# GpSimd makes the low half of each weight slab in four operations of 512 columns instead of one of 2048

### What is the reference?

```python
proj = u @ w_in[l]                              # 1024 x 5120, then attention, conv, gates
x = x + merged @ w_o[l]
h = rms_norm(x, norm2_g[l]) @ w_mlp_in[l]       # 1024 x 4096
x = x + jnp.square(jax.nn.relu(h)) @ w_mlp_out[l]
...
gate, up = jnp.split(x @ w_in, 2, axis=-1)      # four such networks, 2816 wide
return (jax.nn.silu(gate) * up) @ w_out
...
r = xr @ w_rkv[0]; k = xk @ w_rkv[1]; v = xv @ w_rkv[2]     # RWKV-7 time mixing, then its scan
```

### What does the change do?

The subtraction of a whole slab becomes four subtractions of 512 columns each, and only the last of them raises the semaphore. Where a slab was subtracted in two halves, each half becomes two operations; the waits and the drain stay where they were.

```diff
             def lo(n, s):
 
                 pool.wait_ge(S["hi_made"], n + 1)
-                tt(w_lo[:, s, :], w_raw[:, s, :], w_hi[:, s, :].bitcast(F32), ALU.subtract).then_inc(S["lo_made"], 1)
+                for a in range(0, SLAB, 512):
+                    inst = tt(w_lo[:, s, a:a + 512], w_raw[:, s, a:a + 512], w_hi[:, s, a:a + 512].bitcast(F32), ALU.subtract)
+                inst.then_inc(S["lo_made"], 1)
...
                 pool.wait_ge(S["hi_half"], count)
-                tt(w_lo[:, 1, 0:1024], w_raw[:, 1, 0:1024], w_hi[:, 1, 0:1024].bitcast(F32), ALU.subtract)
-                pool.wait_ge(S["hi_made"], n + 1)
-                tt(w_lo[:, 1, 1024:2048], w_raw[:, 1, 1024:2048], w_hi[:, 1, 1024:2048].bitcast(F32), ALU.subtract)
+                for a in range(0, SLAB, 512):
+                    if a == 1024:
+                        pool.wait_ge(S["hi_made"], n + 1)
+                    tt(w_lo[:, 1, a:a + 512], w_raw[:, 1, a:a + 512], w_hi[:, 1, a:a + 512].bitcast(F32), ALU.subtract)
                 pool.drain()
```

### What did one profiled run look like?

How to read it: one execution, slowest core, us unless ns; L and a number is a source line. 1 busy time by engine, 2 the same in 40 slices (tenths; PEclk the granted TensorE clock), 3 DMA queues, 4 the chain that set the end, 5 groups by cost and what they waited for, 6 DMA issues and landing times.

```text
span 3104.9 us, 46104 instructions
## 1 busy us (share of the span) xinstructions
PE 2972.8 (96%) x19286; PEld 2360.7 (76%) x19286; DVE 1041.9 (34%) x1521; ACT 949.4 (31%) x1100; POOL 1263.3 (41%) x443
## 2 busy tenths in 40 slices
PE   7999999999999988899899999999999999999998
PEld 6768778887888865668787788876888867678886
DVE  4441242223212136535553412126211155431213
ACT  3243232223222226633342322223222236422222
POOL 4353434444344442223332444444444447434443
PEclk9999999999999998999999999999999999999999
DMA  4202222222222222341201222231222220122222
GB/s 179 95 28 95 92 85 95 95 95 83 94 95 95 95 81 79 151 147 41 64 27 63 74 92 93 94 107 68 95 95 95 95 85 28 68 73 92 94 93 81
DMA packets 42703, 271.63 MB, mean 87 GB/s; under 512 B 4752, under 2 KB 4880, under 8 KB 12720
## 3 DMA queue, kind: packets, MB, share of 16 engines
q1 hardware_dynamic: 39312, 252.64, 22.8%
q10 hardware_dynamic: 3232, 16.65, 1.4%
HBM read 254.59 MB, written 14.68 MB: 87 GB/s over the span
## 4 chain that ended last, share of the span: by engine, by line
issue 59%; PE 20%; POOL 18%; DVE 3%; DVEq 0%; POOLq 0%; ACT 0%; ACTq 0%
POOL w_lo L538 16%; PE ps L844 7%; PE ps L670 3%; PE ps L672 3%; PE ps L671 3%; POOL ybuf L611 1%; PE ps L757 1%; PE ps L797 1%; PE ps L734 1%; POOL x_res L638 1%; DVE work L1596 0%; PE ps L829 0%; PE ps L816 0%; PE ps L764 0%; DVE work L1679 0%
## 5 line engine op out<-in xcount | busy, mean ns | idle before, releaser
L538 POOL TENSOR_TENSOR w_lo<-w_raw,w_hi 128x2048 fp32r<-128x2048 f32 x220 | 1024.5, 4657 | 1532.0 <-ACT w_hi L1160 1523.1
L670 PE MATMUL ps<-act_hi,w_hi 128*128 128x512 f32 x2240 | 894.0, 399 | 39.5 <-DVE act_lo L1624 22.2
L671 PE MATMUL ps<-act_lo,w_hi 128*128 128x512 f32 x2240 | 886.9, 396 | 0.0
L672 PE MATMUL ps<-act_hi,w_lo 128*128 128x512 f32 x2240 | 886.8, 396 | 0.0
L1160 ACT CAST w_hi<-w_raw 128x2048 fp32r<-128x2048 f32 x219 | 417.4, 1906 | 1043.4 <-PE ps L672 1017.6
L670 PEld LDWEIGHTS ps<-act_hi,w_hi 128*128 128x128 f32 x2240 | 423.7, 189 | 153.7 <-issue 24.1
L672 PEld LDWEIGHTS ps<-act_hi,w_lo 128*128 128x128 f32 x2240 | 423.8, 189 | 99.9
L671 PEld LDWEIGHTS ps<-act_lo,w_hi 128*128 128x128 f32 x2240 | 424.1, 189 | 99.3 <-issue 1.7
L670 PE MATMUL ps<-hid_hi,w_hi 128*128 128x512 f32 x1184 | 469.4, 396 | 5.5 <-POOL w_lo L538 4.3
L672 PE MATMUL ps<-hid_hi,w_lo 128*128 128x512 f32 x1184 | 467.1, 394 | 0.0
L671 PE MATMUL ps<-hid_lo,w_hi 128*128 128x512 f32 x1120 | 441.9, 395 | 0.0
(11 more groups left out here) (260 smaller groups left out, 2459.1 us busy)
## 6 DMA issues: line engine op xcount, KB each, us to landing
w_raw<-stream SPq DMA_DIRECT2D x224, 1024.0 KB, 4.8
spill<-work ACTq DMA_DIRECT2D x3, 2048.0 KB, 7.5
scratch<-spill SPq DMA_DIRECT2D x24, 256.0 KB, 3.9
work<-bias_in SPq DMA_DIRECT2D x1, 3072.0 KB, 18.7
work<-spill SPq DMA_DIRECT2D x12, 256.0 KB, 3.2
x_res<-x_in SPq DMA_DIRECT2D x2, 1024.0 KB, 7.9
spill<-work ACTq DMA_DIRECT2D x2, 1024.0 KB, 3.9
spill<-area ACTq DMA_DIRECT2D x1, 2048.0 KB, 9.7
```

The costliest lines, as they stand in the source:

```text
L538: tt(w_lo[:, s, :], w_raw[:, s, :], w_hi[:, s, :].bitcast(F32), ALU.subtract).then_inc(S["lo_made"], 1)
L670: mm(out, wh, hi[:, k, :], start=(k == 0) if begin is None else begin, stop=False)
L671: mm(out, wh, lo[:, k, :], start=False, stop=False)
L672: return mm(out, wl, hi[:, k, :], start=False, stop=end)
```

### How fast was the old version?

| | before |
|---|---|
| median of 3 runs | 3112.61 us (3112.45 to 3115.02) |
| the profiled execution's own time | 3106.72 us |
| its span | 3104.9 us |
| TensorE matmul busy | 2972.8 us (96%) |
| VectorE busy | 1041.9 us (34%) |
| ScalarE busy | 949.4 us (31%) |
| GpSimd busy | 1263.3 us (41%), 443 instructions |
| GpSimd, `w_lo` subtraction of 2048 columns | 220 times, 1024.5 us, 4657 ns each |
| ScalarE, `w_hi` cast of 2048 columns | 219 times, 417.4 us, 1906 ns each |
| mean granted clock of TensorE | 0.976 |

### What was expected?

The prediction took TensorE, busy 96% of the span, to bound the kernel. Twelve waits times 0.27 us gave 3.2 us, 3.5 with two slabs at the last place; 3112.6 + 3.5 = 3116 us, range 3112 to 3121.

### What happened to the run time?

Run time stayed within half a per cent, down by 0.45%.

The change made the kernel faster: 3094.86 us median (3088.15 to 3103.45, 17 runs) against 3110.11 us for the kernel before on the same chips (3099.01 to 3119.13, 17 runs). The ratio is 0.9955 with a 95% interval of 0.9943 to 0.9966, so 14 us. The profiled execution took 3093.16 us (span 3091.4 us, granted clock 0.978); that of before 3106.72 us (span 3104.9 us, 0.976).

A forecast was written before the change was run, and what follows sets the result against it.

The forecast's parts named there:

- Nothing is removed from the path: Whole kernel: TensorE's instructions, the casts and the loads stay, so no time was credited against the 3.5 us added.
- the places where TensorE waits on GpSimd's semaphore: Lines 670 and 1082: all waits for the low half come to only 19 us; faster had chance 0.04.
- The extra per slab: Subtraction of a slab on GpSimd: three more operations cost 0.27 us, taken between readings of 0.24 and 0.34.
- operations of other shapes: Whole slab 4.62 us against a half 2.35 gave 0.24 us; 512-column operations of 1.27 us, starting 1.23 apart, gave 0.34.
- the twelve places where TensorE waited for the low half: Eleven waits at line 670 and one at line 1082, where alone the 0.27 us counts: 3.2 us.
- the mechanism of the prediction: Each added operation has a fixed cost; it lengthens the kernel only where TensorE waits for the low half.
- the last of them, counted twice in its sum: The last waiting place has two slabs back to back, raising the sum from 3.2 to 3.5 us.
- The way to a slower kernel: Short subtractions beside VectorE: 0.5 us more on each of four operations at twelve places, about 3140 us; slower had chance 0.19.
- The statement that VectorE works little while most subtractions run: At the twelve waiting places: VectorE works little during most of these subtractions, so the 3140 us case is unlikely for all.

### Why was the prediction wrong?

It forecast 3116 us (3112 to 3121), 3.5 us slower than before, with a chance of 0.04 for faster. The kernel became 14 us faster (ratio 0.9955, 0.9943 to 0.9966).

**What caused the gain.** VectorE stood still behind GpSimd's long subtraction. At the norms it adds squares with both operands in SBUF; beside a subtraction of 2048 columns such an addition of 1.22 us took 4.90 us, and with subtractions of 512 columns 1.58 us. TensorE waits for these sums at the end of a norm: before the change three times for 11.0 us in all, after it not at all. Much of the gain then came through TensorE's clock. Behind the third network TensorE was idle for 4.34 us, within which its granted clock fell to 0.5 (1.2 GHz of 2.4), and the next 24 small matmuls took 5.28 us; without that wait they took 2.84 us. Over the norms behind the first three networks 13.9 us were saved, 4.5 us of them idle time of TensorE and 9.4 us busy time of the same matmuls.

With short operations in only the 52 slabs at the norms, the start and the mixing of the RWKV inputs, the kernel took 0.9941 of the time before (0.9919 to 0.9962); with short ones in the other 172 slabs alone, 1.0006 (0.9989 to 1.0023). With every operation left long, but one per norm moved behind VectorE's additions, it took 0.9959 (0.9942 to 0.9977). By the traces the gain is 4.6 us at the norm behind the first network, 2.6 us in the mixing, 4.3 us behind the second network and 3.4 us behind the third, 14.9 us in all. In the mixing the held instruction is a scalar-tensor-tensor one with two operands in SBUF: 0.74 us alone, up to 5.05 us before and up to 1.79 us after.

The Trainium skill, page "SBUF — State Buffer", section "Who interferes with whom", has a rule for this pair: a VectorE instruction with two SBUF inputs contends with a GpSimd instruction that reads SBUF, one with at most one SBUF input does not unless it is in a two-port mode, and the shared pair of ports that they contend for is an exclusive lock. The traces agree: 4.90 us for the addition with two SBUF operands, 0.69 us for the one with a PSUM operand beside the same subtraction. The page also counts tensor-scalar operations in a two-port mode among those that can contend; the four scalings of the identity took 3.91 us instead of 0.88 beside GpSimd, which agrees, though no run shows the mode they ran in.

**The step that failed** is "Nothing is removed from the path: TensorE's instructions, the casts and the loads stay". The list left out VectorE's instructions at the norms, which are on the path and hold GpSimd's time inside them. It also took the time of TensorE's matmuls as given by their number, and 9.5 us of it went (2972.8 to 2963.3 us for the same 19286). The prediction looked for GpSimd's influence only in the places where TensorE waits on GpSimd's semaphore, 19 us in all, and took that as the most that could be won. A stop of this kind is busy time of the stopped engine. What would have shown it was the spread of durations: the same 128x1024 addition at 1.22 and at 4.90 us, and a mean of 1.83 us for the 36 of them.

**The size of the cost** was too low as well. The extra per slab was put at 0.27 us from operations of other shapes, and it is 0.42 us (5.04 against 4.62). Of the twelve places where TensorE waited for the low half, eight waited 0.40 to 0.43 us longer, as the mechanism of the prediction has it. But at the last of them, counted twice in its sum, the wait fell from 5.8 to 3.6 us, and one other rose by 1.4. All twelve together rose by 2.2 us, against 3.5 forecast: the cost per slab was too low and the number of places where it counts too high, so it is in part luck that the sum is as near as it is. Up to the first network the kernel lost 3.6 us, of which only 1.1 us is such waits; 1.3 us more is the wait at the start, and 1.3 us is busy time of TensorE. Beside the cost, a gain four times as large was not seen.

**The way to a slower kernel** had the right pair of engines and the wrong side. Its condition was that short operations suffer more from VectorE working beside them. They do: four of them took 6.44 us at a norm instead of 5.04. But TensorE did not wait for that slab, while it did wait for VectorE.

**The statement that VectorE works little while most subtractions run** is true of the steady stretches, and of no use, since the gain comes from the few at the norms.

**What stays open.** The norm before the first network became 1.5 us shorter after the change, but also 1.3 us shorter with short operations only outside it; and the attention with the last network became 1.9 us shorter, but 1.7 us with short operations only outside the attention. These two are not put down to VectorE's waits. In both, TensorE's idle time is the same before and after (2.2 us; 6.0 us in the part where the attention differs), and what differs is one stretch of 3.4 us at a granted clock of 0.5, which the kernel before has and the kernel after has not. Why it comes in one kernel and not in the other is not shown.

### What carries over to other kernels?

When two engines work on SBUF beside each other, compare the shortest and the mean duration of the same instruction before trusting the views of waits: where they differ, the engine may be held by another one inside its busy time, and their timelines side by side tell. An operation off the critical path on GpSimd should be cut, or moved, where VectorE's work on SBUF is on the path, and can be left whole elsewhere: here that kept the whole gain (0.9941), and in its trace the 3.6 us lost in front of the first network was gone. In time it is not shown to be better than short operations everywhere (0.9955), as the intervals overlap. Cutting has a price per piece, here 0.13 to 0.14 us, and a held instruction waits for the rest of one piece. With pieces of 256 columns the norms and the mixing gained 17.1 us instead of 14.9, but the kernel was 13.2 us behind at the first network instead of 3.6, and in all it took 0.9966 of the time before (0.9949 to 0.9984).

### What did the runs show of the hardware that was not expected?

A held VectorE instruction ends about its own length after the GpSimd operation under way: 1.08 to 1.09 us after it for an addition of 1.22 us, with GpSimd operations of 2048, 1024, 512 and 256 columns alike. The stop goes both ways, 4.90 us for VectorE in the kernel before, 6.44 us instead of 5.04 for GpSimd in the kernel after.

The RWKV scan differs between executions by more than the change brings. Stretches of the whole scan and a few us around it, kernel with short operations only at the norms (columns: stretch, us, busy time of TensorE matmul, weight load, VectorE, ScalarE, GpSimd, granted clock, DMA share, GB/s):

```profile
1336.00:1684.00 348.00, 322.54 (x7531) 271.94 (x7530) 164.33 (x358) 110.98 (x182) 108.70 (x86) 0.91 0.17 57
```

and kernel with short operations only elsewhere:

```profile
1347.00:1679.00 332.00, 306.83 (x7532) 260.03 (x7531) 167.72 (x358) 110.91 (x182) 103.70 (x74) 0.95 0.18 60
```

The scan took 348 us at a granted clock of 0.91 in the one and 332 us at 0.95 in the other, with 340 us at 0.94 in the kernel before. Few of GpSimd's subtractions run there. Single executions of one kernel lie up to 30 us apart (3096.66 to 3126.84 us for the kernel before), and the scan is a likely place of it, but with one trace for each kernel this is not shown. It is why the stages of the table, and not the spans of single executions, were compared. What sets the clock in this stretch was not tried.
